# Expert tiles ordered by input half, gather pieces read a stage later, one more tile place, and decay factors multiplied in the inverse stage

### What is the reference?

```python
def expert_choice_ffn(h, w_router, w_gate, w_up, w_down):    # 16 experts, 32 tokens each
    aff = jax.nn.softmax(logits, axis=-1)
    g, idx = lax.top_k(aff.transpose(0, 2, 1), cap)
    xs = jax.vmap(lambda hb, ib: hb[ib])(h, idx)             # gather
    a = jnp.einsum('becd,edf->becf', xs, w_gate)
    u = jnp.einsum('becd,edf->becf', xs, w_up)
    y = jnp.einsum('becf,efd->becd', jax.nn.silu(a) * u, w_down)
    y = y * g[..., None].astype(y.dtype)
...
def _rwkv7_recurrence(r, w, k, v, kk, b):
    def step(S, inp):
        sa = jnp.einsum('bhvk,bhk->bhv', S, kk_t)
        S = (S * w_t[:, :, None, :]
             - sa[..., :, None] * b_t[:, :, None, :]
             + v_t[..., :, None] * k_t[:, :, None, :])
        return S, jnp.einsum('bhvk,bhk->bhv', S, r_t)
```

### What was edited?

1. The four gate/up tiles of an expert come by input half (`kh`) and then by output half (`hf`), where they came by output half first. The first two tiles need only the first four input chunks. The next expert's first product now waits for both halves of the hidden values before it.
2. `mix_route_stage` gathers the even pieces, and piece 1 into bank 3; VectorE reads the odd pieces in `moe_stage`. With two streams the last piece is gathered between the first and the second tile of the first expert. The third tile waits for the odd columns.
3. In the last expert layer, which has one stream, the gathered token array takes half the room, and one more place (`ROOMY`) is opened there. `ONCE` and `ROOMY` open one tile sooner than `MIXED`.
4. The multiplies of two key arrays by the decay factors `E` go from the mixer's end into the inverse stage, where TensorE begins with two transposes that don't need them. The copy of `U` goes from the end of the inverse stage to behind the first step of the recurrence, which reads the products from their bank.

```diff
-            for piece in range(2 * S):
-                K.mark(gather(pe, M, S, 0, piece, K.PS[:, piece, :]), K.pe2)
+            for s in range(S):
+                K.mark(gather(pe, M, S, 0, 2 * s, K.PS[:, s, :]), K.pe2)
+            K.mark(gather(pe, M, S, 0, 1, K.PS[:, 3, :]), K.pe2)
...
-            for piece in range(1, 2 * S, 2):
-                v.wait_ge(K.pe2.h, K.pe2.at(piece + 1))
-                for out, src, c, s in expert_columns(M, 0, piece, K.PS[:, piece, :]):
-                    st.go(v.tensor_scalar(out, src, ga[:, c, s:s + 1], shift[:, c, s:s + 1], ALU.mult, ALU.add))
...
                     if e > 0:
-                        pe.wait_ge(K.dve.h, K.dve.at(2 * e - 1))
-                    gate_up(e, 0)
+                        pe.wait_ge(K.dve.h, K.dve.at(2 * e))
+                    gate_up(e, 0, 0)
+                    if e == 0:
+                        for s in range(1, S):
+                            K.mark(gather(pe, M, S, 0, 2 * s + 1, K.PS[:, 4, :]), K.remained)
+                    gate_up(e, 0, 1)
                 if e > 0:
                     turn_hidden(e - 1)
                 if e < NE:
-                    gate_up(e, 1)
+                    if e == 0:
+                        pe.wait_ge(K.remread.h, K.remread.at(4 * S))
+                    gate_up(e, 1, 0)
+                    gate_up(e, 1, 1)
...
+            for s in range(S):
+                if s > 0:
+                    v.wait_ge(K.remained.h, K.remained.at(s))
+                for out, src, c, _s in expert_columns(M, 0, 2 * s + 1, K.PS[:, 3 + s, :]):
+                    K.mark(v.tensor_scalar(out, src, ga[:, c, s:s + 1], shift[:, c, s:s + 1], ALU.mult, ALU.add), K.remread)
...
-                if p == 42:
-                    v.wait_ge(K.prepared.h, K.prepared.at(4))
-                    st.go(v.tensor_tensor(k_, k_, E, ALU.mult))
-                    st(v.tensor_tensor(A_, A_, E, ALU.mult))
...
-            form(0, Bt, Q)
-            form(1, Bt, R)
-            turn(2, Bt)
-            form(3, Kt, Q)
+            turn(0, V)
+            turn(1, Q)
+            pe.wait_ge(K.prep.h, K.prep.at(1))
+            form(2, Bt, Q)
+            form(3, Bt, R)
+            pe.wait_ge(K.flipread.h, K.flipread.at(1))
+            turn(0, Bt)
+            pe.wait_ge(K.prep.h, K.prep.at(2))
+            pe.wait_ge(K.flipread.h, K.flipread.at(2))
+            form(1, Kt, Q)
             pe.wait_ge(K.masked.h, K.masked.at(1))
-            turn(0, Q)
+            form(2, Kt, R)
             pe.wait_ge(K.masked.h, K.masked.at(2))
-            form(1, Kt, R)
-            pe.wait_ge(K.flipread.h, K.flipread.at(1))
-            turn(2, Kt)
-            pe.wait_ge(K.masked.h, K.masked.at(3))
-            turn(3, V)
-            pe.wait_ge(K.flipread.h, K.flipread.at(2))
+            turn(3, Kt)
+            pe.wait_ge(K.flipread.h, K.flipread.at(3))
...
+            K.mark(v.tensor_tensor(Bt, Bt, E, ALU.mult), K.prep)
+            K.mark(v.tensor_tensor(Kt, Kt, E, ALU.mult), K.prep)
+            v.wait_ge(K.prep.h, K.prep.at(2))
+            masked(0, 2, LT, K.strict)
+            masked(1, 3, RB, K.incl)
...
-            v.wait_ge(K.pe.h, K.pe.at(2 * LEVELS + 2))
-            st(v.tensor_copy(U, K.PS[:, 0:2, :]))
...
-                    K.mark(v.tensor_scalar(SA[o, i, :], U[o, i, :], -1.0, None, ALU.mult), K.dve)
+                    K.mark(v.tensor_scalar(SA[o, i, :], K.PS[o, i, :], -1.0, None, ALU.mult), K.dve)
+                    st(v.tensor_copy(U, K.PS[:, 0:2, :]))
...
-        gu = [[(TILE, T["gate_up"][layer, e, h, k]) for h in range(2) for k in range(2)] for e in range(NE)]
+        gu = [[(TILE, T["gate_up"][layer, e, h, k]) for k in range(2) for h in range(2)] for e in range(NE)]
...
-        K.place_tiles(allowed, {0: [SPARE], **{TILES1 * layer + ROUTED - 2: [MIXED, ONCE] for layer in range(layers1)}},
+        K.place_tiles(allowed, {0: [SPARE], **{TILES1 * layer + ROUTED - 3: [ONCE] + [ROOMY] * (layer == DEPTH - 1) for layer in range(layers1)},
+                                  **{TILES1 * layer + ROUTED - 2: [MIXED] for layer in range(layers1)}},
                       {TILES1 * (layer + 1): [MIXED] for layer in range(layers1)})
```

More of the change, by code:

```diff
@@ L27 @@
 SLOTS = 6
-SPARE, MIXED, ONCE = 6, 7, 8
+SPARE, MIXED, ONCE, ROOMY = 6, 7, 8, 9
 ROUTED = 17
@@ L31 @@
 MIX = 6144
+ROOM = 2048
 TILE = KC * 512
@@ L82, in sig @@
             return s
-        self.landed = [sig(f"weights_landed_{k}") for k in range(SLOTS + 3)]
+        self.landed = [sig(f"weights_landed_{k}") for k in range(SLOTS + 4)]
         self.used = sig("weights_used")
@@ L148, in __init__ @@
         self.staged = sig("expert_inputs_ready")
+        self.remained = sig("remaining_tokens_gathered")
+        self.remread = sig("remaining_inputs_ready")
         self.given = sig("shares_turned_and_read")
@@ L1024, in _ @@
                 K.mark(a_.activation(rows[:, t, :], K.PS[:, t, :], ACT.Copy), K.odd)
-            for piece in range(0, 2 * S, 2):
-                a_.wait_ge(K.pe2.h, K.pe2.at(piece + 1))
-                for out, src, c, s in expert_columns(M, 0, piece, K.PS[:, piece, :]):
+            for i in range(S):
+                a_.wait_ge(K.pe2.h, K.pe2.at(i + 1))
+                for out, src, c, s in expert_columns(M, 0, 2 * i, K.PS[:, i, :]):
                     K.mark(a_.activation(out, src, ACT.Identity, scale=ga[:, c, s:s + 1], bias=shift[:, c, s:s + 1]), K.act)
@@ L1146, in _, with gate_up @@
         def _(pe):
[L1147 to L1153, removed]
+            def gate_up(e, kh, hf):
+                n = first(e) + 2 * kh + hf
+                K.arrived(pe, n)
+                w = K.slot(n).rearrange("p (k j f) -> p k j f", k=4, j=2)
+                for k in range(4):
+                    x = M.XS[e // 4 % 2][:, 4 * kh + k, e % 4, 0:S * CAP]
                     for j in range(2):
-                        m = pe.matmul(K.PS[64 * j:64 * j + S * CAP, hf, :], x, w[:, k % 4, j, :], start=k == 0, stop=k == KC - 1,
+                        m = pe.matmul(K.PS[64 * j:64 * j + S * CAP, hf, :], x, w[:, k, j, :], start=kh + k == 0, stop=4 * kh + k == KC - 1,
                                       tile_position=(0, 64 * j))
-                    if k % 4 == 3:
-                        K.mark(m, K.used)
+                K.mark(m, K.used)
             def turn_hidden(e):
@@ L1241, in act_hidden @@
                 for hf in range(2):
-                    a_.wait_ge(K.used.h, first(e) + 2 * hf + 2)
+                    a_.wait_ge(K.used.h, first(e) + 2 + hf + 1)
                     K.mark(a_.activation(hs[64:64 + S * CAP, hf, :], K.PS[0:S * CAP, hf, :], ACT.Silu), K.act)
@@ L1393, in block1 @@
         M = Arrays()
[L1394 to L1397, removed]
+        near, wide = 14336 if last else 4096, CAP * streams * 4 * KC
+        M.Htm = A[:, 0:TT * D * streams].rearrange("p (i f) -> p i f", i=TT * streams)
+        M.hs, M.hT = A[:, near:near + 1024].rearrange("p (h f) -> p h f", h=2), A[:, near + 1024:near + 1536].rearrange("p (k s) -> p k s", k=KC)
+        M.Pg, M.selr, M.GT = (A[:, near + 1536:near + 2048], A[:, 11264:11776]), (A[:, 11776:12288], A[:, 16384:16896]), \
+            (A[:, 10240:10752], A[:, 10752:11264])
+        M.XS = [A[:, 12288 + wide * b:12288 + wide * (b + 1)].rearrange("p (k e s) -> p k e s", k=KC, e=4) for b in range(2)]
         M.Y = [K.H[:, 2048 * b:2048 * b + 2048].rearrange("p (s f) -> p s f", s=2) for b in range(2)]
@@ L2111, in paired_units, with rwkv_inverse_stage @@
     return last
-def rwkv_inverse_stage(K, Q, R, Kt, Bt, V, LT, MT, RK, RB, Vt, Ktt, Btt, Qtt, X, XT, Pr, off, levels, eye, MV, U, XQ):
+def rwkv_inverse_stage(K, E, Q, R, Kt, Bt, V, LT, MT, RK, RB, Vt, Ktt, Btt, Qtt, X, XT, Pr, off, levels, eye, MV, U, XQ):
     LEVELS = 6
@@ L2222, in mask @@
                 return v.tensor_tensor(off, LT, bc(levels[:, b, :], 1, TT * NH), ALU.mult)
-            masked(0, 0, LT, K.strict)
-            masked(1, 1, RB, K.incl)
-            v.wait_ge(K.flipped.h, K.flipped.at(1))
+            K.mark(v.tensor_tensor(Bt, Bt, E, ALU.mult), K.prep)
[3 more added lines that the diff above has]
+            masked(1, 3, RB, K.incl)
+            v.wait_ge(K.flipped.h, K.flipped.at(3))
             v.wait_ge(K.masked.h, K.masked.at(1))
             st(mask(0))
-            masked(2, 3, MT, K.strict)
-            v.wait_ge(K.flipped.h, K.flipped.at(2))
+            masked(2, 1, MT, K.strict)
             K.mark(v.tensor_copy(X, bc(eye, 1, TT * NH)), K.dve)
@@ L2233, in _ @@
             K.mark(v.tensor_tensor(XT, X, off, ALU.subtract), K.dve2)
-            masked(3, 1, RK, K.incl)
+            masked(3, 2, RK, K.incl)
             v.wait_ge(K.pe.h, K.pe.at(2))
@@ L2257, in _ @@
                                     K.PS[:, 2 + b, :].rearrange("p (a i t) -> p a i t", a=4, i=TT)))
-            v.wait_ge(K.pe.h, K.pe.at(2 * LEVELS + 2))
-            st(v.tensor_copy(U, K.PS[:, 0:2, :]))
+            st.settle()
```

(11 more changed lines are left out.)

### What does the profiler show before the change?

One profiled execution on the slowest core, in us unless ns is written; L12 is line 12 of the kernel. 1 busy time (PEld: TensorE's weight loads), 2 busy tenths in 40 slices (PEclk: granted clock), 3 DMA queues, 4 the chain that ended last, 5 costly groups with the idle time before them and its releaser, 6 DMA issues. The chain is left out here.

```text
span 2968.9 us, 36512 instructions
## 1 busy us (share of the span) xinstructions
PE 2766.5 (93%) x16086; PEld 1904.5 (64%) x16086; DVE 744.9 (25%) x1552; ACT 436.6 (15%) x896; POOL 0.2 (0%) x4
## 2 busy tenths in 40 slices
PE   7999998988998988878999999999999999999998
PEld 3664433333665322223888888888888888788887
DVE  1242111112232110102111456411121143653111
ACT  2032111111222110001000312000010031121000
POOL 0000000000000000000000000000000000000000
PEclk9999999999999999999999999999999999999999
DMA  8333999999756999999345331234434453302340
GB/s 335 135 161 156 390 427 427 428 427 428 316 227 243 428 428 426 428 428 400 142 155 191 131 140 61 86 129 145 152 145 153 159 180 113 141 21 110 135 162 28
DMA packets 59384, 691.53 MB, mean 233 GB/s; under 512 B 10384, under 2 KB 13072, under 8 KB 14448
## 3 DMA queue, kind: packets, MB, share of 16 engines
q1 hardware_dynamic: 55408, 685.59, 57.3%
q10 hardware_dynamic: 3840, 3.93, 0.4%
HBM read 688.45 MB, written 1.05 MB: 232 GB/s over the span
## 5 line engine op out<-in xcount | busy, mean ns | idle before, releaser
L1453 PE MATMUL banks<-main,weight_ring 128*128 128x256 f32 x2560 | 559.4, 379 | 6.6 <-DVE main L1550 6.6
L1453 PEld LDWEIGHTS banks<-main,weight_ring 128*128 128x128 f32 x2560 | 486.1, 190 | 74.0 <-issue 8.1
L1155 PE MATMUL banks<-weight_ring,main 128*64 128x512 f32 (+1 forms) x1520 | 343.0, 597 | 37.9 <-DMA weight_ring<-in_gate_up 33.9
L1464 PE MATMUL banks<-main,weight_ring 128*128 128x256 f32 x1408 | 310.4, 379 | 0.0
L1464 PEld LDWEIGHTS banks<-main,weight_ring 128*128 128x128 f32 x1408 | 267.5, 190 | 36.4
L1662 PE MATMUL banks<-main,weight_ring 128*128 128x256 f32 x1248 | 274.9, 380 | 0.0
L1155 PEld LDWEIGHTS banks<-weight_ring,main 128*64 128x64 f32 (+1 forms) x1520 | 96.1, 124 | 258.9 <-issue 198.6
L1662 PEld LDWEIGHTS banks<-main,weight_ring 128*128 128x128 f32 x1248 | 236.3, 190 | 35.9 <-issue 4.5
L1546 DVE TENSOR_TENSOR main<-banks,tmp 128x256 f32<-128x256 f32 x88 | 37.4, 425 | 697.3 <-PE banks L1453 695.3
L1181 PE MATMUL banks<-weight_ring,main 128*32 128x512 f32 (+1 forms) x752 | 171.0, 599 | 38.7 <-DMA weight_ring<-in_down 38.7
L1277 DVE TENSOR_TENSOR main<-banks,main 64x512 f32<-64x512 f32 (+1 forms) x64 | 44.3, 692 | 494.5 <-ACT main L1243 494.5
(11 more groups left out here) (403 smaller groups left out, 2636.5 us busy)
## 6 DMA issues: line engine op xcount, KB each, us to landing
weight_ring<-in_gate_up SPq DMA_DIRECT2D x95, 2048.0 KB, 34.5
weight_ring<-in_down SPq DMA_DIRECT2D x45, 2048.0 KB, 35.3
weight_ring<-in_f_in SPq DMA_DIRECT2D x44, 2048.0 KB, 7.7
weight_ring<-in_mix_in SPq DMA_DIRECT2D x24, 2048.0 KB, 7.8
weight_ring<-in_ada_w SPq DMA_DIRECT2D x22, 2048.0 KB, 16.5
weight_ring<-in_f_out SPq DMA_DIRECT2D x44, 1024.0 KB, 4.8
constants<-in_gate_up SPq DMA_DIRECT2D x17, 2048.0 KB, 34.3
main<-in_gate_up SPq DMA_DIRECT2D x16, 2048.0 KB, 31.3
```

Of the source, the lines that this page charges most:

```text
L1155: m = pe.matmul(K.PS[64 * j:64 * j + S * CAP, hf, :], x, w[:, k % 4, j, :], start=k == 0, stop=k == KC - 1, tile_position=(0, 64 * j))
L1453: m = pe.matmul(K.PS[:, 4 + c, g * SEQ:(g + 1) * SEQ], w[:, k, g, c * P:(c + 1) * P], H[:, k, :], start=g + k == 0, stop=g == 1 and k == K ...
L1464: m = pe.matmul(K.PS[:, o // 2, (o % 2) * SEQ:(o % 2 + 1) * SEQ], w[:, c, o * P:(o + 1) * P], hid[:, b, c, :], start=first and c == 0 and ...
```

### How fast was the old version?

| | |
|---|---|
| time, median of three | 2969.76 us (2969.42 to 2974.86) |
| profiled execution: time, span | 2970.68 us, 2968.9 us |
| granted TensorE clock, mean | 0.987 |
| TensorE busy | 2766.5 us (93%) |
| VectorE busy | 744.9 us (25%) |
| ScalarE busy | 436.6 us (15%) |
| HBM read | 688.45 MB, 232 GB/s over the span |
| TensorE waiting for gate/up tiles in the ring | 33.9 us, 34 times |
| TensorE waiting for down tiles in the ring | 38.7 us, 31 times |

### What was expected?

Weight transfers were taken to bound each expert stage (DMA share 1.01 at 428 GB/s in the second). Savings of 6.3 + 2.7 + 6.2 = 15.2 us gave 2954.5 us, range 2948 to 2962 us.

### Did it help?

The kernel now needs 0.63% less time.

The changed kernel takes 2952.1 us (2950.76 to 2953.39, four executions) against 2971.17 us for the kernel before, executed beside it. The ratio is 0.9937, with a 95% interval of 0.9925 to 0.9948: faster by 15 to 22 us.

What follows compares the result with a forecast made beforehand.

Steps and rivals of the forecast that it cites:

- All three terms: Second expert layer 6.3 us, first expert layer 2.7 us and RWKV inverse in two layers 6.2 us, each a saving.
- the 6.3 us forecast: Second expert layer: 4.9 us from one tile loaded ahead in a tenth place, 1.37 us from the last columns' read.
- the pause at the opening: Start of the second expert stage, 945 to 955 us: DMA falls to 336 and 236 GB/s, a pause to fill.
- the 2.7 us forecast: First expert layer: opening 3.7 us sooner by one gather piece and one read, less about 1 us lost.
- about 1 us: First expert layer: DMA time without a released place, because the remaining gather stands between the first two tiles.
- 6.2 us forecast: RWKV inverse, twice 3.1 us: about 2.2 us from multiplies behind transposes, 0.9 us from the moved copy.
- The way to the other side: VectorE's extra 2.46 us in the inverse delays masks and releases end in longer waits: about 2972 us; within 0.2% 0.08.
- The other condition: Expert stages: earlier releases end in a longer wait behind both hidden halves; with delayed masks, about 2972 us.

### Why was the prediction right?

The time, 2952.1 us, lies inside the range of 2948 to 2962 us, and faster was forecast at 0.90. The forecast was 15.2 us less, and 19 us less were measured (ratio 0.9937, 0.9925 to 0.9948). All three terms have the right sign; two are near their size and one is not. In part the nearness of the sum is luck: where the forecast had 6.3, 2.7 and 6.2 us, the traces show 6.8, 0.3 and 7.6 us for the change, 14.7 us in all, and 5.2 us more of the 19.9 between the two profiled executions have other causes, most of it TensorE's clock.

**The main cause.** Two parts of about the same size make the gain. One is the RWKV part: alone it took 5.3 to 11.9 us off (2962.1 against 2970.6 us), since TensorE's waits ahead of the two inverse stages and the two recurrences fell by 6.8 us in all; from the last scatter of the second expert stage to the end the profiled execution is 7.55 us shorter. The other is the second expert stage: 8.74 us less between the output projection and the stage's last scatter, of which 5.2 us are a weight tile that is loaded ahead, while the DMA was idle before, and 1.9 us are not the change's, most of them the slow clock of the execution before. The remaining 3.6 us of the profiled difference are 0.3 us in the first expert stage and 3.3 us in two stretches that the change doesn't touch, 1.6 us of it TensorE's clock and 1.7 us in the first 30 us of the execution.

**Second expert stage: the 6.3 us forecast hold.** The forecast had 4.9 us for one tile loaded ahead in one more place, the tenth, while the DMA was idle, and 1.4 us for the last columns read beside the first products. The stage runs at 427 GB/s in its middle, 428 before. The kernel with the RWKV part alone has the old plan of places and runs its first tile at the full clock; its stage is 1.92 us shorter than before's. Measured against that one, the changed kernel's stage is 8.74 - 1.92 = 6.8 us shorter, with the tenth place and the earlier opening alone 5.2 us and with the reads alone 1.5 us.

The pause that was filled is not the one that the prediction pointed at. It named the pause at the opening (945 to 955 us before), where 3.3 us of transfers are missing; after the change the opening still lacks as much, 3.7 us between 940 and 950 us. The tile went into an earlier and longer pause, about 10 us behind the first tile of the output projection, which only the places opened one tile sooner could use. The windows view of the kernel before, and of the changed one:

```profile
915.00:920.00 5.00, 5.00 (x26) 4.36 (x26) 0.97 (x2) 1.64 (x9) 0.00 (x0) 1.00 0.02 3
```

```profile
915.00:920.00 5.00, 4.64 (x25) 3.79 (x23) 0.97 (x2) 1.59 (x9) 0.00 (x0) 1.00 0.99 419
```

No run has the tenth place without the earlier opening; by these rows, and not by a run, a tenth place opened no sooner than the others would have had at most the 3.3 us at the opening to fill.

Against the profile of the kernel before, the changed kernel's stage is 8.7 us shorter, because there the first tile ran slow. The timeline of the kernel before, and of the changed one:

```profile
945.24 5.32 PE L1155 MATMUL banks<-weight_ring,main 128*32 128x512 f32 x16 [2.00 <-PEq L926]
```

```profile
939.29 3.63 PE L1154 MATMUL banks<-weight_ring,main 128*32 128x512 f32 x16 [0.32 <-PEq L929]
```

TensorE stood idle for 2.0 us before the one and 0.3 us before the other, and the granted clock of the stretch from 945 to 950 us was 0.66 before: part of it was at the lower level of 1.2 GHz. The Trainium skill's "TensorE: Matmul & The Clock Gate", section "What's actually happening", says that the lower clock is the default and that activity releases it; the rows agree, but idle of that length doesn't always bring the lower clock: in the kernel with the tenth place and the earlier opening alone the same 2.0 us were followed by 3.63 us.

**First expert stage: the 2.7 us forecast failed; 0.3 us came.** The forecast was 3.7 us by a sooner opening of the stage, less 1 us that would be lost again behind it. The step that failed is this "about 1 us". The stage did open sooner, by 3.3 us of the 3.7 forecast (295.76 against 300.80 us, less the 1.7 us that the whole execution was already ahead): the gather ahead of it was 1.7 us shorter, where 2.3 us were counted, and the wait behind the gather 1.6 us. But 3.0 us of it went again before the next layer. The prediction counted the gather between the first two tiles, and that count holds: the second release of a tile came 5.6 us behind the first (299.45 and 305.02 us below), 0.7 us more than a transfer takes. It overlooked what the earlier opening of the once-only place does in this layer. That place takes one tile and is never filled again. Opened one tile sooner, it holds the first tile of the second expert, the fifth that is used, where it held the seventh. The four tiles released ahead of it keep the DMA busy for about 4 x 4.9 = 20 us, and the next release that starts a transfer came 9.4 us after the fourth one. The queue of transfers (SP) of the changed kernel, start and us:

```profile
299.45 0.33 SPq L226 DMA_DIRECT2D weight_ring<-in_down  x1
305.02 3.76 SPq L226 DMA_DIRECT2D weight_ring<-in_gate_up  x2
311.89 0.33 SPq L226 DMA_DIRECT2D constants<-in_gate_up  x1
321.33 0.33 SPq L226 DMA_DIRECT2D weight_ring<-in_gate_up  x1
```

Between 320 and 330 us the transfers fell to 331 GB/s. With the place opened in that layer as late as before, the stretch moved 428 GB/s and the loss behind the opening was 0.7 us in place of 3.0 us. The earlier opening bought nothing there in exchange, since the DMA already had a pause ahead of the first release and the layer has no tenth place to fill.

**RWKV: 6.2 us forecast, 7.1 to 7.7 us in the traces, 5.3 to 11.9 us in the times.** The mechanism is the forecast one. TensorE's wait ahead of each inverse stage fell from 3.4 to 1.1 us, since the two multiplies (1.23 us each) run beside two transposes, and the wait ahead of each recurrence fell from 2.1 to 1.0 us, since the copy (1.22 us) no longer ends the stage. That is 2 x (2.3 + 1.1) = 6.8 us over both layers; 0.9 us per copy was forecast and 1.1 to 1.2 us came. Some of it is lost and some gained in what follows, and the forecast had a term for neither. Lost: TensorE stops inside the inverse's start-up, for 1.7 and 0.8 us, and waits for no engine there. Gained: behind the long wait the clock was often low, which cost 1.5 us in each layer of the execution before, on the first 128 products and the 8 matmuls behind them. 6.8 + 3.0 - 2.5 is 7.3 of the 7.55 us. The first 128 products of the inverse, in the kernel before and in the changed one:

```profile
1804.26 3.62 PE L2135 MATMUL banks<-main 64*64 64x64 f32 x128 [3.40 <-PEq L1616]
```

```profile
1791.42 2.74 PE L2143 MATMUL banks<-main 64*64 64x64 f32 x128
```

Seven of the ten inverse stages traced behind a wait of 3.3 or 3.4 us took 3.58 to 4.58 us for them, three took 2.74 us; all six behind a wait of 1.1 us took 2.74 us.

**The way to the other side did not come about.** The prediction's strongest way was that VectorE, with 2.46 us more in the inverse, would hold up the masks. It didn't: the first product of the inversion came 14.45 us sooner than before, when the end of the stage before it was 12.35 us ahead. The other condition, a longer wait behind both halves of the hidden values, did not show either: in the waits of the changed kernel no wait of a gate or up product is put down to VectorE.

**What stays open.** The parts measured alone add up to less than the whole: 8.6 us for the RWKV part (ratio 0.9971) and 4.2 us for the tile order, the later reads and the tenth place together (ratio 0.9986), 12.8 us, against 18.7 us for the change. The gap is 6 us, and the three intervals taken together leave about 5.4 us either way, so it lies at the edge of chance. The traces offer a reason, not a proof: the stretch from the last scatter to the end took 1581.0 to 1586.8 us in five executions without the whole RWKV part and 1573.3 to 1573.9 us in three with it, so the part is worth 7 to 13 us there, the more the more often the clock falls without it. In line with it, the times of kernels without the whole part spread over 9 to 12 us and of kernels with it over 2.6 to 5.1 us, but the first have 10 to 23 executions each and the second 4 to 7. No run here forces or prevents a fall with all else equal.

### What carries over to other kernels?

In a stage that its transfers fill, look for every pause of the DMA ahead of it, also one well before its opening: a tile loaded there is worth its whole transfer time (5.2 us measured for 4.9), while a sooner start is worth only what the releases behind it can keep busy. A place that is used once is a release that starts nothing; work out which tile it will hold, and keep it away from the first few. Work at the seam of two stages, done by an engine off the critical path, can go behind the first work of the next stage that doesn't need it, and removing 1 or 2 us of TensorE's idle at a seam can also save the slow clock behind it.

### What was not expected of the hardware?

The granted clock falls behind idle of 2.0 to 3.4 us at the stage seams in some executions and not in others, with the same instructions: the first tile of the second expert stage took 5.32 or 3.63 us behind the same 2.0 us, and 128 small products 2.74 or up to 4.58 us behind the same 3.3 us. A stretch that the change leaves alone made 1.6 us of the profiled difference in this way: sixteen matmuls of the value projection in the second layer took 5.39 us before (granted clock 0.72 around them) and 3.70 us after. Another 1.7 us came in the first 30 us, where the programs are the same too; there eight matmuls took 1.86 us before and 1.05 us after. The clock's records of the kernel before begin only at 27 us, so they can't say whether it was the clock.

In the inverse stage TensorE stops in the middle of a series of products that wait for nothing in between. The timeline of the changed kernel:

```profile
1795.12 0.97 PE L2143 MATMUL banks<-main 64*64 64x64 f32 x33
1797.79 2.15 PE L2143 MATMUL banks<-main 64*64 64x64 f32 x95 [1.70 <-issue]
```

The stop comes behind the 185th matmul of the stage here (16 + 128 + 8 + 33), behind the 186th with the RWKV part alone, and behind the 186th (128 + 8 + 50) with the tile order alone and with both expert parts, in the old order of the work; in the second layer behind the 239th or 240th, and only in the new order. So the place goes by the count of instructions and not by what they compute. But the kernel before, the one with the tenth place alone and the one with the copy of U alone do not stop there.

The transfers of instructions tell the cases apart. In the profile of the changed kernel a queue of its own brings instructions (109 transfers of 16 KB), and one of them lands at 1796.5 us, 1.3 us ahead of the end of the stop. All eight stops in the inverse start-ups traced end 1.2 to 1.5 us behind the landing of such a transfer. In the eight start-ups that do not stop, the same transfer landed at least 1.7 us before TensorE reached that matmul: in the kernel before it landed at 1808.6 us, and TensorE, at the lower clock, came there at 1810.4 us. This fits a TensorE that waits for its next block of instructions, and it would mean that part of what the faster start-up gains it meets again as this stop; no run here changes the loading of instructions alone. The Trainium skill's "Runtime: NRT & Kernel Launch", section "Instruction fetch mechanics", says that instructions are fetched in blocks; the 16 KB transfers agree. It also says that a branch out of the loaded blocks stalls the engine; no run here tests whether a branch made these blocks late.
